# Low parts of the next stage's first two weight slots: VectorE in place of GpSimd at four changes of stage

## The chip, the cores and the metric

The kernel runs on one core of one Trainium2 chip. The metric is the time of one execution on the device in microseconds (us); lower is better. Engines are named as the profile names them: PE is TensorE (matmul), PEld its weight load, DVE is VectorE, ACT is ScalarE, POOL is GpSimd, SP is SyncE, whose queue issues the weight loads.

## The reference, cut to what matters

The input is 256 tokens of width 2048. Seven blocks follow one another: four with a layer norm behind each (SSD, FOX, MLA and S5 mixers), then a mixed self-attention, a cross-attention to a memory, and a gated feed-forward block (FFN), each of these with an RMS norm ahead of it. Each block projects its input with large weight matrices, does its own work between them and projects back, and the result is added to the residual:

```
h = layer_norm(ALPHA * h + mixer(h) , g, b)          # SSD, FOX, MLA, S5
x = x + mixed(rms_norm(x, g_mix)) @ w_out            # MIX
x = x + cross(rms_norm(x, g_cross), memory) @ w_co   # CROSS
x = x + ffn(rms_norm(x, g_ffn))                      # FFN, then a last rms_norm
```

All of it is float32. All weights together are some 590 MB, read once.

## The kernel before, in words

**Weights in slots.** The host lays all weights out as one stream of slots of 128 x 2048 float32 (1 MB; some are narrower). SP loads slot n into `raw`, a ring of six. A product of float32 accuracy is made of three cheaper ones: ACT rounds the slot to its high part `WH` (`split_high`, L687, a ring of four), DVE subtracts to get the low part `WL` (`split_low`, L695, a ring of six), and the activations are split likewise into `XH` and `XL` (or `YH` and `YL`). PE then adds up xh·wh + xh·wl + xl·wh (`products`, L728 to L730; `half_products`, L791 to L793, for the last products of a stage). The semaphores `hi_ready` and `lo_ready` count slots in their order, so the low part of slot n may only be announced behind that of slot n-1. `slots_used` counts the slots that PE has finished with; ACT waits for it before it overwrites a place of `WH`, SP before it overwrites one of `raw`.

**The change of a stage.** The last four slots of a stage hold its output projection. Its product is made in two halves of 128 tokens (tt = 0 and 1), each in four blocks of 512 columns (c = 0 to 3). `last_products` is PE's part, `last_splits` ACT's, `last_out` DVE's. For each half and block, DVE adds the product to the residual `acc` and takes its statistics (`add_half`: L821 and L825). After the four blocks of a half comes its normalization. `layer_norm` aggregates the statistics (L960), asks GpSimd for the power -0.5 (L966), makes a first pass over `acc` in two pieces (L970: minus mean, times gain), waits for the power and makes the second pass (L975), which announces `src_ready` once per piece. `rms_norm` aggregates, squares the mean (L987), adds (L989), waits for the power and makes one pass (L995). Then the normalized rows are turned for the next stage: PE transposes blocks of 4 x 128 columns (`turn_groups`, L881; q = 0 to 3 is the first half, 4 to 7 the second), ACT copies them to `XH` (`turn_high`, L891), and DVE subtracts to get `XL` (`turn_low`, L899).

**What PE does next.** `first_products` begins the next stage with the first two slots on the first half's 128 tokens alone (12 products each, 24 in all), each behind one more block of `XL` and behind `lo_ready` of its slot. Then it turns blocks 4 and 5 (behind `src_ready` of the second half), does the same two slots on the second half's tokens behind the `XL` of those blocks, turning 6 and 7 in between, and goes on with whole slots.

**Who makes which low part at the change.** With the last four slots at `slot` to `slot`+3, the next stage's first slots are `slot`+4, `slot`+5 and so on. ACT makes their high parts in `last_splits`: `slot`+4 ahead of the copies of blocks 0 and 1, `slot`+5 right behind these. DVE, in `last_out`, makes the low parts from `slot`+6 on, behind the second half's normalization. Those of `slot`+4 and `slot`+5 are made by GpSimd: `norm_powers` answers DVE's two requests for a power at a change of stage (L1002), and between the first answer and the second it calls `first_lows`, which waits for the first half's normalization (`src_ready`) and then subtracts each slot in two pieces of 128 x 1024 (`low_in_halves`, L711). At the entry of S5 it makes only the first slot there, and the second later.

**The order of the engines** is written out by hand: each engine has one instruction stream, and waits in it hold all that stands behind. Five of the calls of `norm_powers` name a slot: FOX, MLA, S5, CROSS and FFN. The calls of `last_out` with a following stage are those at the ends of SSD (next: FOX), FOX (next: MLA), MLA (next: S5), MIX (next: CROSS) and CROSS (next: FFN); in the last one DVE also has work of the cross-attention between the first half's additions.

Of the kernel before, what the change touches and what calls it, by code (L numbers as in the profile page):

```python
# [46 lines left out]
FOX_SLOT = SSD_GROUPS * 16 + 1  # L47
MLA_SLOT = FOX_SLOT + 4 * 20 + 1
S5_SLOT = MLA_SLOT + 9 + 4 * 12
CKV_SLOT = S5_SLOT + 64  # L50
MIX_SLOT = CKV_SLOT + 8
CROSS_SLOT = MIX_SLOT + 8 * 12
FFN_SLOT = CROSS_SLOT + 8
# [248 lines left out]
def wait(engine, sem, at, k=0):  # L302

    at = at.plus(k) if isinstance(at, At) else At(at + k)
    if at.it is not None:
        assert at.step + at.first > 0
        engine.wait_ge(sem, at.value())
    elif at.first > 0:
        engine.wait_ge(sem, at.first)
# [31 lines left out]
def program(nc, a, keep):  # L341
# [326 lines left out]
    def slot_width(n):  # L668

        i = n.first + n.step * (n.it is not None)  # L670
        if i < 4 or i < FOX_SLOT - 16 and (i - 1) % 16 >= 12:
            return SLOT // 2
        r = n.first + n.step - MIX_SLOT
        if not 0 <= r < CROSS_SLOT - MIX_SLOT:
            return SLOT
        return 4 * 384 if r < 8 or (r - 8) % 12 < 8 else 2 * N
# [12 lines left out]
    def split_low(dve, n, early=False):  # L689

        if n.it is None and (n.first >= SLOTS or (n.first in EARLY and not early)):
            return
        wait(dve, hi_ready, n, 1)
        at = slice(0, slot_width(n))
        nc.vector.tensor_tensor(WL[:, n.first % RING, at], raw[:, n.first % RING, at],  # L695
                                WH[:, n.first % PARTS, at].bitcast(F32), ALU.subtract).then_inc(lo_ready, 1)

    def first_lows(pool, slot, r):

        pool.wait_ge(src_ready, 4 * (r - 1) + 2)  # L700
        for n in range(slot, slot + (1 if slot == S5_SLOT else 2)):
            low_in_halves(pool, n)
# [110 lines left out]
    def add_half(dve, slot, tt, c):  # L813

        if tt == 0:
            half_count[0] += 1
            dve.wait_ge(half_done, half_count[0])
        else:
            dve.wait_ge(slots_used, slot + c + 1)
        at = acc[:, tt, c * N:c * N + N]  # L820
        ins = nc.vector.tensor_tensor(at, at, bank[c][:, :], ALU.add)  # L821
        if c % 2:
            ins.then_inc(free[c // 2], 1)
        dve.drain()
        nc.vector.bn_stats(stats[:, tt, c, :], at)  # L825
# [68 lines left out]
    def turn_low(dve, i, lo=0, hi=8):  # L894
        for q in range(lo, hi):
            tt, c = q // 4, 4 * (q % 4)
            dve.wait_ge(xh_ready, 8 * i + q + 1)
            at = (slice(None), slice(c, c + 4), slice(tt * P, tt * P + P))
            nc.vector.tensor_tensor(XL[at], bank[4 + q % 4][:, :].rearrange("p (k t) -> p k t", k=4),  # L899
                                    XH[at].bitcast(F32), ALU.subtract).then_inc(xl_ready, 1)  # L900
# [16 lines left out]
    def last_out(dve, slot, i, norm, begun=False, low_second=None, beside=None):  # L917

        if not begun:
            split_low(dve, At(slot + LEAD))  # L920
        for c in range(4):
            if beside is not None:
                beside(c)
            add_half(dve, slot, 0, c)
            if low_second is not None and c == 1:
                low_second()
        norm(dve, 0)
        for c in range(3):
            add_half(dve, slot, 1, c)
        if i is not None:  # L930
            turn_low(dve, i, 0, 2)
        add_half(dve, slot, 1, 3)
        norm(dve, 1)
        if i is not None:
            turn_low(dve, i, 2, 6)
            dve.wait_ge(lo_ready, slot + 3 + LEAD)
            split_low(dve, At(slot + 3 + LEAD))
            turn_low(dve, i, 6, 7)
            split_low(dve, At(slot + 4 + LEAD), True)
            turn_low(dve, i, 7, 8)  # L940
# [58 lines left out]
    def power(pool, count, lo=0, hi=TT):  # L999

        wait(pool, pow_asked, count)
        nc.gpsimd.tensor_tensor(powout[:, lo:hi], powin[:, lo:hi], con[:, C_NHALF:C_NHALF + hi - lo],  # L1002
                                ALU.pow).then_inc(pow_done, 1)

    def norm_powers(pool, slot=None, r=None):

        for tt in range(TT):
            served_pool[0] += 1
            power(pool, served_pool[0], tt, tt + 1)
            if tt == 0 and slot is not None:  # L1010
                first_lows(pool, slot, r)
# [10 lines left out]
    def load_norm(pool, r):  # L1022

        if r > 1:
            pool.wait_ge(src_ready, 4 * (r - 1))
        pool.dma_start(gain[:, :], a["gains"][r - 1, :].partition_broadcast(P)).then_inc(norm_loaded, 16)
        if r in LAYER_NORMS:
            pool.dma_start(offs[:, :], a["ln_b"][LAYER_NORMS.index(r), :].partition_broadcast(P)).then_inc(norm_loaded, 16)
# [507 lines left out]
    def ssd_pool(pool):  # L1536
        pool.wait_ge(dt_rows, 1)
        pool.dma_start(acs_dram, acsT).then_inc(acs_stored, 16)
        pool.wait_ge(acs_stored, 16)
        load_decay_rows(pool, At(0))  # L1540
        load_norm(pool, 1)
        with pool.Fori(1, SSD_GROUPS) as it:
            load_decay_rows(pool, At(0, 1, it))
            power(pool, At(0, 1, it))
        for tt in range(TT):
            power(pool, At(SSD_GROUPS + tt), tt, tt + 1)
        served_pool[0] += SSD_GROUPS + 1
# [1954 lines left out]
    @block.gpsimd  # L3502
    def _(pool):
        pool.dma_start(ident, a["con"][:, C_ID:C_ID + P]).then_inc(ident_loaded, 16)
        pool.wait_ge(x_loaded[1], 16)
        pool.dma_start(con[:, C_TRI:CONSTS], a["con"][:, C_TRI:CONSTS]).then_inc(params_loaded, 16)
        pool.dma_start(hrow[:, :], a["ssd_rows"].rearrange("o h -> (o h)").partition_broadcast(P)).then_inc(params_loaded, 16)
        pool.dma_start(hcol[:, :], a["ssd_cols"]).then_inc(params_loaded, 16)
        pool.dma_start(cw[:, :, :], a["ssd_taps"]).then_inc(params_loaded, 16)
        pool.dma_start(nw[:, :], a["ssd_norm"]).then_inc(params_loaded, 16)  # L3510
        pool.wait_ge(params_loaded, 80)
        ssd_pool(pool)
        pool.dma_start(fcol[:, :], a["fox_bias"]).then_inc(params_loaded, 16)
        norm_powers(pool, FOX_SLOT, 1)
        load_norm(pool, 2)
        pool.wait_ge(gate_rows, 1)
        pool.dma_start(cum_dram, cumT[:, :]).then_inc(cum_stored, 16)
        pool.wait_ge(cum_stored, 16)
        pool.wait_ge(cum_done, 1)
        pool.dma_start(cumk[:, 2:FOX_HEADS, :].rearrange("p h t -> p (h t)"),  # L3520
                       cum_dram[2:FOX_HEADS, :].rearrange("h t -> (h t)").partition_broadcast(P)).then_inc(cumk_loaded, 16)
        norm_powers(pool, MLA_SLOT, 2)
        load_norm(pool, 3)
        pool.dma_start(angi[:, :], a["positions"]).then_inc(params_loaded, 16)
        pool.dma_start(latw[:, :], a["lat_w"].rearrange("o h -> (o h)").partition_broadcast(P)).then_inc(params_loaded, 16)
        pool.dma_start(par5, a["s5_par"]).then_inc(par_loaded, 16)
        served_pool[0] += 1
        power(pool, served_pool[0], 0, 4)
        s5_powers(pool)
        pool.wait_ge(headl_ready, MIX_HEAD)  # L3530
        pool.dma_start(d5[:, :], a["s5_d"]).then_inc(s5_loaded, 16)
        pool.dma_start(bg5[:, :], a["s5_bglu"]).then_inc(s5_loaded, 16)
        nc.gpsimd.memset(bs5[:, :, :, :, :].rearrange("p x j s i -> p (x j s i)"), 0.0)
        nc.gpsimd.memset(cs5[:, :, :, :, :].rearrange("p x j n i -> p (x j n i)"), 0.0)
        nc.gpsimd.memset(halfpi[:, :], np.pi / 2)
        pool.drain().then_inc(zeroed, 1)
        norm_powers(pool, S5_SLOT, 3)
        s5_pool(pool)
        pool.wait_ge(bs_ready, 16)
        pool.wait_ge(csel_ready, 16)  # L3540
        load_norm(pool, 4)
        memory_pool(pool)
        mix_pool(pool)
        norm_powers(pool, CROSS_SLOT, 7)
        load_norm(pool, 8)
        norm_powers(pool, FFN_SLOT, 8)
        load_norm(pool, 9)
        pool.dma_start(fw[:, :, :], a["ff_taps"]).then_inc(fw_loaded, 16)
        norm_powers(pool)
# [72 lines left out]
```

## Time and profile before

| what | value |
|---|---|
| median of 3 runs | 3444.34 us (3444.27 to 3446.84) |
| the profiled execution, its own time | 3446.93 us |
| its span, first to last instruction | 3445.2 us |
| mean granted clock of TensorE | 0.991 |
| PE busy | 3351.3 us, 97% |
| DVE busy | 2385.9 us, 69% |
| ACT busy | 1547.8 us, 45% |
| POOL busy | 234.3 us, 7% |
| read from HBM | 590.84 MB |

The shares are means over the whole span. A change of stage lasts some 30 to 40 us, so what happens in one is read from the timeline of that stretch, engine by engine, and from the chain of waits there. In a timeline row the columns are start, duration, engine, source line, operation, what it writes from what it reads, the shape, how many instructions were merged, and in brackets the idle time of that engine just before with what ended it. A matmul's duration of 0.39 us is longer than the distance of 0.23 us to the next one, since they are pipelined. The queue view of the loads is not needed: no load and no queue is touched.

### The profile page before, as it was taken

The page shows a single profiled execution, that of the slowest core. Times are in us where ns is not written, and L with a number is a line of the kernel's source. Part 1 is how long each engine was busy: PE and PEld are TensorE (multiplying, and loading weights), DVE is VectorE, ACT ScalarE, POOL GpSimd, SP SyncE. Part 2 cuts the span into 40 slices and gives each one's busy share as a digit, 9 for nine tenths or more (in the row PEclk, how much of TensorE's full clock was granted, in tenths as well). Part 3 has the DMA queues.
Part 4 walks back from the last instruction along what each step waited for, and adds up shares of the span by engine and source line. Part 5 has one row for each costly group of instructions (what it writes and reads, how often), then busy time and mean ns, then how long its engine had stood idle before and what let it go on. Part 6 is the DMA issues. An engine that isn't in the chain of part 4 may idle for free.

```text
span 3445.2 us, 47802 instructions
## 1 busy us (share of the span) xinstructions
PE 3351.3 (97%) x18278; PEld 2905.9 (84%) x18278; DVE 2385.9 (69%) x3140; ACT 1547.8 (45%) x1909; POOL 234.3 (7%) x273
## 2 busy tenths in 40 slices
PE   8999999999999999999999999999998999999998
PEld 7888888878888878887999998899996888888886
DVE  6877777785555566666899967776657666556565
ACT  4444444444444444443687754444443444443342
POOL 0000000010000013630100000000001100000000
PEclk9999999999999999999999999999999999999999
DMA  6455555545554553443433356645544555555553
GB/s 243 170 184 183 183 183 183 208 163 188 178 177 173 182 189 125 174 155 124 155 116 119 125 198 225 201 156 177 175 157 156 197 183 193 185 188 189 184 191 113
DMA packets 90944, 598.39 MB, mean 174 GB/s; under 512 B 10768, under 2 KB 10848, under 8 KB 29728
## 3 DMA queue, kind: packets, MB, share of 16 engines
q1 hardware_dynamic: 83376, 557.88, 45.8%
q0 software_dynamic: 7408, 38.33, 3.2%
q8 instruction: 107, 1.75, 0.2%
q14 instruction: 53, 0.43, 0.0%
HBM read 590.84 MB, written 5.32 MB: 173 GB/s over the span
## 4 chain that ended last, share of the span: by engine, by line
PE 65%; issue 15%; DVE 12%; DVEq 4%; ACT 2%; DMA 1%; ACTq 0%; POOL 0%; POOLq 0%
PE banks L728 18%; PE banks L730 18%; PE banks L729 18%; DVE WL L695 3%; DVE xc L1421 1%; PE banks L746 1%; PE banks L748 1%; PE banks L747 1%; PE banks L1591 1%; DVEq L2662 1%; ACT WH L687 1%; DVE stats L825 1%; PE banks L1066 1%; DVEq L2652 1%; PE banks L3317 1%
## 5 line engine op out<-in xcount | busy, mean ns | idle before, releaser
L695 DVE TENSOR_TENSOR WL<-raw,WH 128x2048 fp32r<-128x2048 f32 (+2 forms) x565 | 1190.3, 2113 | 464.9 <-ACT WH L687 450.7
L687 ACT ACTIVATE WH<-raw 128x2048 fp32r<-128x2048 f32 (+2 forms) x575 | 1017.0, 1774 | 773.8 <-PE banks L730 681.8
L728 PE MATMUL banks<-WH,XH 128*128 128x512 f32 (+2 forms) x2784 | 1056.7, 380 | 24.4 <-POOL WL L711 8.5
L730 PE MATMUL banks<-WH,XL 128*128 128x512 f32 (+2 forms) x2784 | 1033.2, 371 | 0.0
L729 PE MATMUL banks<-WL,XH 128*128 128x512 f32 (+2 forms) x2784 | 1032.0, 371 | 0.0
L728 PEld LDWEIGHTS banks<-WH,XH 128*128 128x128 f32 x2784 | 526.1, 189 | 110.5 <-issue 21.7
L730 PEld LDWEIGHTS banks<-WH,XL 128*128 128x128 f32 x2784 | 525.8, 189 | 81.0
L729 PEld LDWEIGHTS banks<-WL,XH 128*128 128x128 f32 x2784 | 526.5, 189 | 77.8 <-issue 1.9
L728 PE MATMUL banks<-WH,YH 128*128 128x512 f32 x976 | 387.0, 397 | 2.3 <-DVE YL L2764 2.0
L730 PE MATMUL banks<-WH,YL 128*128 128x512 f32 x976 | 380.3, 390 | 0.0
L729 PE MATMUL banks<-WL,YH 128*128 128x512 f32 x976 | 380.2, 390 | 0.0
L746 PE MATMUL banks<-XH,WH 128*128 128x256 f32 x768 | 222.3, 290 | 1.6 <-DVE XL L899 1.6
L728 PEld LDWEIGHTS banks<-WH,YH 128*128 128x128 f32 x976 | 183.3, 188 | 44.3 <-issue 5.3
L748 PE MATMUL banks<-XL,WH 128*128 128x256 f32 x768 | 217.6, 283 | 0.0
L747 PE MATMUL banks<-XH,WL 128*128 128x256 f32 x768 | 217.6, 283 | 0.0
L730 PEld LDWEIGHTS banks<-WH,YL 128*128 128x128 f32 x976 | 183.2, 188 | 38.6
L729 PEld LDWEIGHTS banks<-WL,YH 128*128 128x128 f32 x976 | 183.4, 188 | 38.1 <-issue 1.7
L834 DVE TENSOR_TENSOR acc<-acc,banks 128x512 f32<-128x512 f32 x272 | 174.1, 681 | 44.3 <-PE banks L730 44.2
L1002 POOL TENSOR_TENSOR powout<-powin,con 128x1 f32<-128x1 f32 (+2 forms) x34 | 29.1, 856 | 1971.1 <-DVE powin L989 1115.7
L746 PEld LDWEIGHTS banks<-XH,WH 128*128 128x128 f32 x768 | 147.7, 192 | 5.9 <-issue 4.0
L747 PEld LDWEIGHTS banks<-XH,WL 128*128 128x128 f32 x768 | 147.7, 192 | 0.0
L748 PEld LDWEIGHTS banks<-XL,WH 128*128 128x128 f32 x768 | 147.4, 192 | 0.0
(442 smaller groups left out, 3570.7 us busy)
## 6 DMA issues: line engine op xcount, KB each, us to landing
raw<-in_stream SPq DMA_DIRECT2D x447, 1024.0 KB, 4.8
raw<-in_stream SPq DMA_DIRECT2D x68, 768.0 KB, 4.2
raw<-in_stream SPq DMA_DIRECT2D x60, 512.0 KB, 3.8
gain<-in_gains POOLq DMA_DIRECT2D x9, 1024.0 KB, 5.2
arow<-acs_scratch POOLq DMA_DIRECT2D x8, 1024.0 KB, 4.9
offs<-in_ln_b POOLq DMA_DIRECT2D x4, 1024.0 KB, 7.2
acc<-in_x SPq DMA_DIRECT2D x2, 1024.0 KB, 7.2
turns_scratch<-trig POOLq DMA_DIRECT2D x16, 128.0 KB, 2.4
```

The lines of the kernel that those rows point to most:

```text
L687: nc.scalar.activation(WH[:, n.first % PARTS, at], raw[:, n.first % RING, at], ACT.Copy).then_inc(hi_ready, 1)
L695: nc.vector.tensor_tensor(WL[:, n.first % RING, at], raw[:, n.first % RING, at], WH[:, n.first % PARTS, at].bitcast(F32), ALU.subtract).th ...
L728: nc.tensor.matmul(out, xh[:, k0 + k, at], wh[:, k, lo:hi], start=start, stop=False)
L729: nc.tensor.matmul(out, xh[:, k0 + k, at], wl[:, k, lo:hi], start=False, stop=False)
L730: ins = nc.tensor.matmul(out, xl[:, k0 + k, at], wh[:, k, lo:hi], start=False, stop=stop)
L746: nc.tensor.matmul(out, wh[:, k, at], XH[:, 4 * s + k, :], start=start, stop=False)
L747: nc.tensor.matmul(out, wl[:, k, at], XH[:, 4 * s + k, :], start=False, stop=False)
L748: ins = nc.tensor.matmul(out, wh[:, k, at], XL[:, 4 * s + k, :], start=False, stop=stop)
L825: nc.vector.bn_stats(stats[:, tt, c, :], at)
L834: ins = nc.vector.tensor_tensor(at, at, pairs[pair][tt][:, :], ALU.add)
L1066: ins = nc.tensor.matmul(bank[4 + c][:, e * 64:e * 64 + 64], em[:, c, e, :], xdt[:, c, e * 64:e * 64 + 64], start=True, stop=True)
L1421: ins = nc.vector.scalar_tensor_tensor(xc[:, k, j:T], b[:, 0:T - j], cwg[:, 3 - j, k:k + 1], xc[:, k, j:T], ALU.mult, ALU.add)
```

## The change

In `last_out`, after the additions of blocks 0 and 1 of the second half, DVE makes the low part of the next stage's first and second slot, unless the next stage is S5. GpSimd no longer makes them at four changes (into FOX, MLA, CROSS and FFN): `norm_powers` is called there without a slot and only answers the two requests for a power. S5's entry is as before.

```diff
@@ last_out @@
         norm(dve, 0)
         for c in range(3):
             add_half(dve, slot, 1, c)
+            if c < 2 and i is not None and slot + 4 != S5_SLOT:
+                split_low(dve, At(slot + 4 + c))
         if i is not None:
             turn_low(dve, i, 0, 2)
         add_half(dve, slot, 1, 3)
@@ the GpSimd stream @@
-        norm_powers(pool, FOX_SLOT, 1)
+        norm_powers(pool)
...
-        norm_powers(pool, MLA_SLOT, 2)
+        norm_powers(pool)
...
-        norm_powers(pool, CROSS_SLOT, 7)
+        norm_powers(pool)
         load_norm(pool, 8)
-        norm_powers(pool, FFN_SLOT, 8)
+        norm_powers(pool)
```

`split_low` waits for the slot's high part and subtracts the whole slot in one instruction:

```
    def split_low(dve, n, early=False):
        if n.it is None and (n.first >= SLOTS or (n.first in EARLY and not early)):
            return
        wait(dve, hi_ready, n, 1)
        at = slice(0, slot_width(n))
        nc.vector.tensor_tensor(WL[:, n.first % RING, at], raw[:, n.first % RING, at],
                                WH[:, n.first % PARTS, at].bitcast(F32), ALU.subtract).then_inc(lo_ready, 1)
```

`EARLY` holds the fourth slot of each stage (its first slot plus 3).

## Rows read from the trace of the kernel before

**Rows 1.** The page, part 1: busy us, share of the span, number of instructions.
```profile
PE 3351.3 (97%) x18278; PEld 2905.9 (84%) x18278; DVE 2385.9 (69%) x3140; ACT 1547.8 (45%) x1909; POOL 234.3 (7%) x273
```

**Rows 2.** The view of line L711; durations in ns; then who waited (us, times).
```profile
L711 POOL TENSOR_TENSOR WL<-raw,WH x20: 2342/2396/2422, 725.8 to 2686.5; 128x1024 fp32r<-128x1024 f32 x20
...
  PE banks L728: 8.5, 6
```

**Rows 3.** The chain of waits, entry of FOX: start us, us, what.
```profile
733.33 3.22 DVE acc L970
```

**Rows 4.** Timeline of DVE, entry of FOX, second half.
```profile
725.66 0.68 DVE L821 TENSOR_TENSOR acc<-acc,banks 128x512 f32<-128x512 f32 x1
...
727.02 0.67 DVE L821 TENSOR_TENSOR acc<-acc,banks 128x512 f32<-128x512 f32 x1
...
732.83 0.26 DVE L960 BATCH_NORM_AGGREGATE mv<-stats 128x2 f32<-128x24 f32 x1 [0.43 <-issue]
...
733.24 4.50 DVE L970 SCALAR_TENSOR_TENSOR acc<-acc,mv,gain 128x1024 f32<-128x1024 f32 x2
```

**Rows 5.** Timeline of POOL, entry of FOX.
```profile
725.82 9.64 POOL L711 TENSOR_TENSOR WL<-raw,WH 128x1024 fp32r<-128x1024 f32 x4 [3.41 <-DVE acc L975]
```

**Rows 6.** The view of line L970: durations in ns, shortest, median, longest.
```profile
L970 DVE SCALAR_TENSOR_TENSOR acc<-acc,mv,gain x16: 1272/1278/3300, 720.7 to 2171.1; 128x1024 f32<-128x1024 f32 x16
```

**Rows 7.** Timeline of DVE, end of CROSS, first half: a subtraction between two additions.
```profile
2664.66 2.28 DVE L695 TENSOR_TENSOR WL<-raw,WH 128x2048 fp32r<-128x2048 f32 x1
2666.86 0.68 DVE L821 TENSOR_TENSOR acc<-acc,banks 128x512 f32<-128x512 f32 x1
```

**Rows 8.** Timeline of ACT: high part of the next stage's second slot, FOX and FFN.
```profile
728.21 1.92 ACT L687 ACTIVATE WH<-raw 128x2048 fp32r<-128x2048 f32 x1
...
2682.19 1.92 ACT L687 ACTIVATE WH<-raw 128x2048 fp32r<-128x2048 f32 x1
```

**Rows 9.** Timeline of PE, entry of FOX: where it begins again after a wait.
```profile
735.61 0.47 PE L728 MATMUL banks<-WH,XH 128*128 128x512 f32 x1 [1.60 <-POOL WL L711]
...
739.16 0.98 PE L881 MATMUL banks<-con,acc 128*128 128x128 f32 x7 [0.56 <-DVE acc L975]
...
742.14 0.50 PE L728 MATMUL banks<-WH,XH 128*128 128x512 f32 x1 [1.90 <-DVE XL L899]
```

**Rows 10.** Timeline of DVE, entry of CROSS: L989 of the first and second half.
```profile
2611.74 0.16 DVE L989 SCALAR_TENSOR_TENSOR powin<-powin,mv 128x1 f32<-128x1 f32 x1
...
2619.15 1.27 DVE L899 TENSOR_TENSOR XL<-banks,XH 128x512 fp32r<-128x512 f32 x2
...
2622.56 2.26 DVE L989 SCALAR_TENSOR_TENSOR powin<-powin,mv 128x1 f32<-128x1 f32 x1
```

**Rows 11.** Timeline of PE, entry of CROSS.
```profile
2620.09 0.55 PE L728 MATMUL banks<-WH,XH 128*128 128x512 f32 x1 [2.73 <-POOL WL L711]
...
2624.94 0.47 PE L728 MATMUL banks<-WH,XH 128*128 128x512 f32 x1 [0.27 <-POOL WL L711]
...
2627.75 1.03 PE L881 MATMUL banks<-con,src 128*128 128x128 f32 x8
2629.89 0.50 PE L728 MATMUL banks<-WH,XH 128*128 128x512 f32 x1 [1.10 <-DVE XL L899]
```

**Rows 12.** Timeline of DVE, entry of FFN, second half.
```profile
2678.09 0.68 DVE L821 TENSOR_TENSOR acc<-acc,banks 128x512 f32<-128x512 f32 x1
...
2684.43 0.69 DVE L821 TENSOR_TENSOR acc<-acc,banks 128x512 f32<-128x512 f32 x1 [0.97 <-PE banks L793]
...
2686.69 2.25 DVE L989 SCALAR_TENSOR_TENSOR powin<-powin,mv 128x1 f32<-128x1 f32 x1
```

**Rows 13.** Timeline of PE, entry of FFN.
```profile
2691.87 1.04 PE L881 MATMUL banks<-con,src 128*128 128x128 f32 x8
2694.00 0.50 PE L728 MATMUL banks<-WH,XH 128*128 128x512 f32 x1 [1.08 <-DVE XL L899]
```

**Rows 14.** Windows, entry of FOX: us, busy by PE, PEld, DVE, ACT, POOL, PEclk, DMA share, GB/s.
```profile
743.00:746.30 3.30, 3.30 (x9) 2.54 (x8) 1.89 (x1) 0.00 (x0) 0.00 (x0) 0.50 1.00 415
```

## The prediction

> **What bounds the kernel now.** I read the page's first part, then the view of the line that the change takes away, then the chain of waits and the engines' timelines at one change of stage, and last the other three changes against it. The page says that TensorE (PE) is busy 97% of the span and VectorE (DVE) 69% [rows 1]: time that PE loses at a change of stage is not won back elsewhere, and DVE's average says nothing of what it does there. Twenty GpSimd (POOL) instructions of L711 make the low parts, each about 2.4 us for half a slot, and PE waited 8.5 us for them in six waits [rows 2]. Sixteen of them go; the four at S5's entry stay. Taken alone this is a gain of up to 8.5 us.
>
> The chain of waits speaks otherwise. At the entry of the FOX stage it does not pass through L711 but through DVE: the additions of the second half, then the first pass of the normalization, which stands there with 3.22 us [rows 3]. DVE's timeline shows why. The additions of the second half come every 1.36 us (727.02 - 725.66) and carry no idle time in brackets; the normalization then begins at 732.83, and its two L970 take 4.50 us [rows 4]. No addition in these rows waits for PE: DVE is behind, not PE. So in this stretch DVE is the bound, and PE's waits for POOL are in front of a later wait for DVE: after its 24 first products PE waits again for L975 and 1.90 us for the XL that follow it [rows 9].
>
> The two L970 are slow because of POOL. L970 takes 1278 ns in the median of 16, the longest 3300 [rows 6]; the long one begins while POOL still runs, and POOL's four pieces end at 725.82 + 9.64 = 735.46 [rows 5]. 733.24 + 3.30 = 736.54 is 1.08 us after that: it was held until POOL was through and then ran. The page "SBUF — State Buffer" of the Trainium skill (section "SBUF: two separate sides") says that a GpSimd instruction and a VectorE one with two SBUF inputs hold one port pair exclusively, each for its whole length; this trace agrees by the 3300 ns.
>
> **The change, part by part.**
>
> *Removed from POOL:* four pieces of L711 at each of four changes. What they cost DVE at FOX is 3300 - 1278 = 2.0 us [rows 6]. MLA repeats FOX, row for row within 0.1 us, so 2.0 there too. At CROSS and FFN the held instruction is L989, 2.26 and 2.25 us where the free one takes 0.16 [rows 10, 12]: 2.1 each. Gain on DVE's chain: 2.0 + 2.0 + 2.1 + 2.1 = 8.2 us. POOL's power (L1002) no longer stands behind L711; its result was needed only after L970, so this gives nothing beyond the 8.2. No DMA, and no instruction of the SP queue, moves. By that page's rule alone, the lock released and nothing else, the time would be 8.2 us shorter.
>
> *Added to DVE:* two whole-slot subtractions (L695) between the second half's additions, in each of four changes. The price is in the trace in the same surroundings: in CROSS an L695 stands between two additions and takes 2666.86 - 2664.66 = 2.20 us [rows 7]. Two make 4.4 us, all of it on the chain, since DVE has no idle time there. From below, the price is nothing only if DVE had 4.4 us of slack; it has not. From above it is 2.20 plus a wait for the high part: at FOX the second high part ends at 728.21 + 1.92 = 730.13 [rows 8], and DVE comes to it at 725.66 + 1.36 + 2.20 + 1.36 = 730.58, so there is no wait; at FFN it ends at 2684.11 [rows 8], DVE comes at 2678.09 + 4.92 = 2683.01 and waits 1.1 us. Behind that wait stand two additions and the XL for PE. But before, the last addition there waited 0.97 us for PE [rows 12], so the end of the additions moves by 4.4 us too: the XL start at 2683.01 + 1.10 + 2.20 + 1.36 = 2687.67, the last addition 1.19 later at 2688.86, against 2684.43.
>
> *FOX and MLA.* DVE's chain grows by 4.4 and shrinks by 2.0: L975 and the XL behind it come 2.4 us later, and PE, which now restarts at 742.14 on that XL [rows 9], restarts at 744.5. The 24 products before it start later as well: the XL of the first two blocks began three additions after 725.66, at 729.74, and now begin at 734.14; the first is there at 734.8 in place of 731.0. Twelve products take 2.99 us (735.61 to 739.16 - 0.56) [rows 9], 24 about 5.8; they end at 740.6, before L975's first half at 739.1 + 2.4 = 741.5. So 2.4 each, with 0.9 us of room.
>
> *CROSS.* DVE's chain grows by 4.4 - 2.1 = 2.3. PE's own chain is as long here: the XL begin at 2619.15 + 4.4 = 2623.55 [rows 10], the first is done at 2624.25, where PE started at 2620.09 [rows 11]; the 24 products end at 2630.05 and the transposes of the next blocks follow, 2.3 us later than 2627.75 [rows 11]. That is with the full clock. The gap before them grows from 2.73 us to 6.9, and in the present kernel the 12 products after the 2.73 took 4.58 us (2620.09 to 2624.94 - 0.27) [rows 11] instead of 2.99: 1.6 lost. With the same loss the 24 would end at 2631.65, 3.9 us later. Part of the slow stretch may lie in the gap itself. I take the middle, 3.1, and keep 2.3 and 3.9 as ends.
>
> *FFN.* The XL of 2687.67 is done at 2688.35; 24 products end at 2694.15, against transposes at 2691.87 [rows 13]: 2.3, and DVE's chain gives 4.4 - 2.1 = 2.3. The gap before is 3.1 us where there was none, longer than the 2.73 that brought a slow stretch in CROSS. Ends 2.3 and 3.9 again; I take 3.1.
>
> *The clock.* At FOX the granted clock was 0.50 (1.2 of 2.4 GHz) from 743.0 to 746.3 [rows 14], after PE had stood still 0.56 and 1.90 us around eight transposes; MLA has the same. Such a stretch costs 1.6 us as in CROSS. At FOX and MLA it can now come earlier, in the longer first gap, where DVE is waited for anyway: 0 to -1.6 each. I take -0.4 each, nearest to no change, since the waits before the restart stay as they are.
>
> **Sum:** 2.4 + 2.4 + 3.1 + 3.1 - 0.8 = +10.2 us. The profiled execution took 3446.93 us (span 3445.2), 2.6 above the median of 3444.34; its sum is 3457.1. Carried to the median it is 3454.5. Nothing later absorbs it: all four stages go on with PE as the bound.
>
> **Rivals.** (a) *Faster: the lows are what PE waits for.* The subtractions hide between the additions, PE finds both slots ready, and its six waits go: 8.5 us less [rows 2], 3435.8. For it stand those waits and the 9.6 us that POOL takes for what DVE does in 4.4. Against it: PE meets DVE's wait next, and DVE's additions have no gaps [rows 4]. It decides if DVE has 4.4 us idle before the normalization. In "Perfetto Trace Analysis" of the Trainium skill, section "Optimizing GPSIMD Operations", other engines are preferred since GpSimd is generally slower; the trace agrees on the piece (9.64 against 4.4) and shows no free time on the other engine. Chance 0.08.
> (b) *No change that can be told: the clock pays back.* The slow stretches of FOX and MLA fall wholly into the new gaps, and CROSS and FFN lose none: 2.4 + 2.4 + 2.3 + 2.3 - 3.2 = 6.2, so 3450.5. For it: PE does useful work at FOX up to 740.6 just before the restart. Against it: the waits just before the restart stay. Chance 0.22.
> (c) *Much slower: the longer gaps slow TensorE at every change.* A slow stretch more at each of the four, none absorbed: 9.4 + 4 x 1.6 = 15.8, so 3460.1. For it: gaps of 3.1 to 6.9 us where 2.73 sufficed. Against it: FOX and MLA have 0.9 us of room before DVE is waited for. "TensorE: Matmul & The Clock Gate" (Part 1) says that an idle TensorE falls back to half clock; the 0.50 in this trace agrees, and by it this case is the likely one. Chance 0.15.
> That the new subtractions do not run can be left out: the slots are not those that the early-out of `split_low` skips, and S5 is named in the condition.
>
> **Numbers.** The forecast has 0.55, with 3451 to 3458 as its own range. A measurement of this kernel tells about 0.2%, 6.9 us, from no change: slower means above 3451.2. Slower gets 0.52 of the forecast, all of (c) and 0.05 of (b), 0.72; same gets 0.03 and 0.17, 0.20; faster (a), 0.08. The range 3447 to 3461 reaches to (b) and (c) and leaves out (a) and the tails, some 0.18.
>
> **What would show it.** In the changed kernel's profile: no L711 before 1600 us and none after 2600; L970 at 1.28 us throughout and L989 at 0.16; two L695 among the second half's L821 with no idle time on DVE except about 1 us at FFN; PE's waits for L711 replaced by longer ones for XL L899 ahead of the first products; the restart after the transposes about 2.4 us later against the start of the second half's additions at FOX and MLA, and 2 to 4 at CROSS and FFN. Wrong it would be if DVE were idle between these additions, if L970 stayed long, or if the stages' ends took the delay back.

## The result, and the profile after

The changed kernel takes 3458.0 us in the median of 7 runs (3455.32 to 3459.88), the kernel before 3445.09 in 7 (3444.27 to 3446.84): a ratio of 1.0033, 95% interval 1.0024 to 1.0043, so slower, and by more than the 0.2% that can be told. The profiled execution is the fastest of the seven, 3455.32 us with a span of 3453.6, which is 8.4 us longer than the span before.

Part 1 of the page, to be read beside [rows 1]:

```profile
PE 3349.2 (97%) x18278; PEld 2904.5 (84%) x18278; DVE 2397.2 (69%) x3148; ACT 1548.2 (45%) x1909; POOL 196.1 (6%) x257
```

Eight instructions more on DVE and 11.3 us more of its time; POOL lost 38.2 us. PE does the same work, so the longer span is waiting.

The view of the line that made the low parts on POOL, and of the first pass of the layer norm (now L972), beside [rows 2] and [rows 6]; durations in ns, shortest, median, longest:

```profile
L711 POOL TENSOR_TENSOR WL<-raw,WH x4: 2366/2414/2427, 1636.6 to 1653.5; 128x1024 fp32r<-128x1024 f32 x4
...
L972 DVE SCALAR_TENSOR_TENSOR acc<-acc,mv,gain x16: 1274/1277/1281, 721.2 to 2173.1; 128x1024 f32<-128x1024 f32 x16
...
L991 DVE SCALAR_TENSOR_TENSOR powin<-powin,mv x10: 159/160/161, 2044.4 to 3446.0; 128x1 f32<-128x1 f32 x10
```

Only S5's four pieces are left, and no first pass is held any more: the longest one fell from 3300 ns to 1281, and the addition in the RMS norm is at 0.16 us everywhere. That much was won. DVE's timeline at the entry of FOX, beside [rows 4], shows what it was paid with:

```profile
726.16 0.68 DVE L821 TENSOR_TENSOR acc<-acc,banks 128x512 f32<-128x512 f32 x1
726.91 0.69 DVE L825 BATCH_NORM_STATS2 stats<-acc 128x6 f32<-128x512 f32 x1
727.53 2.27 DVE L695 TENSOR_TENSOR WL<-raw,WH 128x2048 fp32r<-128x2048 f32 x1
729.72 0.68 DVE L821 TENSOR_TENSOR acc<-acc,banks 128x512 f32<-128x512 f32 x1
...
734.66 1.27 DVE L899 TENSOR_TENSOR XL<-banks,XH 128x512 fp32r<-128x512 f32 x2
735.84 0.68 DVE L821 TENSOR_TENSOR acc<-acc,banks 128x512 f32<-128x512 f32 x1
...
738.15 2.47 DVE L972 SCALAR_TENSOR_TENSOR acc<-acc,mv,gain 128x1024 f32<-128x1024 f32 x2
740.70 2.48 DVE L977 SCALAR_TENSOR_TENSOR acc<-acc,powout,offs 128x1024 f32<-128x1024 f32 x2
```

The additions follow without a gap, and each subtraction stands between two of them for 729.72 - 727.53 = 2.19 us. The second pass begins 740.70 - 726.16 = 14.54 us after the first addition; before it began 12.16 us after 725.66 [rows 4], as DVE's timeline there has it:

```profile
737.82 2.48 DVE L975 SCALAR_TENSOR_TENSOR acc<-acc,powout,offs 128x1024 f32<-128x1024 f32 x2
```

That is +2.4.

PE's timeline there, beside [rows 9], and its windows, beside [rows 14]:

```profile
735.43 0.77 PE L728 MATMUL banks<-WH,XH 128*128 128x512 f32 x1 [4.40 <-issue]
...
743.55 1.04 PE L881 MATMUL banks<-con,acc 128*128 128x128 f32 x8
745.56 0.50 PE L728 MATMUL banks<-WH,XH 128*128 128x512 f32 x1 [0.97 <-DVE XL L899]
```

```profile
735.40:743.60 8.20, 8.17 (x25) 6.50 (x26) 7.53 (x10) 0.00 (x0) 1.65 (x2) 0.66 0.00 1
743.60:745.50 1.90, 0.99 (x9) 0.75 (x7) 1.46 (x4) 1.31 (x3) 0.99 (x2) 1.00 0.19 73
745.50:748.40 2.90, 2.84 (x12) 2.32 (x13) 2.80 (x3) 1.58 (x1) 0.00 (x0) 1.00 1.01 424
```

PE stands still for 4.40 us (the profile writes "issue"; the XL that it waits for ends at 735.35), and its 24 products then take 8.1 us at a mean granted clock of 0.66 in place of 5.8. The products behind the restart run at full clock, which before they did not. In this trace the slow stretch has moved.

At CROSS the gap is the longest, and at FFN DVE waits for a high part, as foreseen. PE at CROSS and DVE at FFN, beside [rows 11] and [rows 12]:

```profile
2625.91 0.76 PE L728 MATMUL banks<-WH,XH 128*128 128x512 f32 x1 [6.96 <-DVE XL L899]
...
2634.27 1.03 PE L881 MATMUL banks<-con,src 128*128 128x128 f32 x8
2636.28 0.50 PE L728 MATMUL banks<-WH,XH 128*128 128x512 f32 x1 [0.98 <-DVE XL L899]
```

```profile
2690.52 2.29 DVE L695 TENSOR_TENSOR WL<-raw,WH 128x2048 fp32r<-128x2048 f32 x1 [1.05 <-ACT WH L687]
```

To compare the four changes, the next table counts from DVE's first addition of the second half, in us, as the timelines of the two kernels give them: to its last addition, to PE's restart behind the transposes, and to PE's third slot of the next stage, where the change of stage is over.

| | FOX | MLA | CROSS | FFN | sum of differences |
|---|---|---|---|---|---|
| last addition, before -> after | 5.28 -> 9.69 | 5.28 -> 9.68 | 5.28 -> 9.68 | 6.33 -> 10.83 | |
| restart | 16.48 -> 19.40 | 16.45 -> 18.51 | 14.83 -> 19.65 | 15.90 -> 18.18 | +12.1 |
| third slot | 24.49 -> 25.83 | 24.38 -> 24.92 | 21.25 -> 26.06 | 22.32 -> 24.59 | +9.0 |

The four changes hold 9.0 of the profiled 8.4 us; the rest of the kernel gave back 0.6. From restart to third slot FOX and MLA regain 1.6 and 1.5: before, the slow stretch lay there.

### The profile page after: what moved, and what is told of

It reads as the page before. It is cut to its first block, busy times and chain, and to the rows that moved or that the text cites. A ratio compares the mean times of both kernels' runs of the same rounds, so it can differ in the third digit from the quotient of the medians.

```text
span 3453.6 us, 47786 instructions
## 1 busy us (share of the span) xinstructions
PE 3349.2 (97%) x18278; PEld 2904.5 (84%) x18278; DVE 2397.2 (69%) x3148; ACT 1548.2 (45%) x1909; POOL 196.1 (6%) x257
## 4 chain that ended last, share of the span: by engine, by line
PE 76%; DVE 12%; issue 5%; DVEq 4%; ACT 2%; ACTq 0%; POOL 0%; DMA 0%; POOLq 0%
PE banks L728 21%; PE banks L730 21%; PE banks L729 21%; DVE WL L695 4%; DVE xc L1423 1%; PE banks L1593 1%; PE banks L746 1%; PE banks L748 1%; PE banks L747 1%; DVEq L2664 1%; PE banks L1068 1%; DVEq L824 1%; PE banks L791 1%; DVEq L2654 1%; PE banks L792 1%
## 5 line engine op out<-in xcount | busy, mean ns | idle before, releaser
L695 DVE TENSOR_TENSOR WL<-raw,WH 128x2048 fp32r<-128x2048 f32 (+2 forms) x573 | 1208.6, 2115 | 467.3 <-ACT WH L687 452.3
```

## The experiments

The theory: DVE is the bound of a change of stage, its chain grew by 4.4 us and lost 2.0 to 2.1 at each, and on top comes TensorE's clock, which falls in the gaps. The rivals are named in the expectations.

**Half of the changes at a time.** The condition in `last_out`, with `norm_powers` given its slot again where the change is left out:

```diff
-            if c < 2 and i is not None and slot + 4 != S5_SLOT:
+            if c < 2 and slot + 4 in (FOX_SLOT, MLA_SLOT):
```

> The change at FOX and MLA alone; CROSS and FFN stay with GpSimd. If the length of VectorE's chain decides (theory): 4.4 more and 2.0 less at each, so PE's restart comes about 2.4 us later at both, +3 to +6 us against the kernel before, with the slow stretches of TensorE's clock as the spread. If the whole loss lay at CROSS and FFN, where PE's own products start late (rival 1): within 1 us of before. Per stage in the trace, from the last quarter's products to the third slot: +2.4 at each by the theory, about 0.8 if the slow stretch moves into the gap.

The other half has (CROSS_SLOT, FFN_SLOT).

> The change at CROSS and FFN alone. Theory: 2.3 us of VectorE's chain at each, and more where the longer gap of PE slows its clock: +5 to +8 us against before. With the run at FOX and MLA alone it should add up to the whole, about 12 us. If the loss is one thing at one place (rival 1), one of the two runs shows it nearly whole.

Measured: FOX and MLA alone 3449.91 us, ratio 1.001 (1.0001 to 1.0019), +4.2 against the median of before in that comparison (3445.67); CROSS and FFN alone 3453.27, ratio 1.0021 (1.0012 to 1.003), +7.6. Together 11.8, near the whole. The loss is not in one place; by the medians CROSS and FFN carry two thirds, where PE's own products are late as well. Rival 1 falls.

**DVE's chain made longer.** Behind each subtraction:

```diff
                 split_low(dve, At(slot + 4 + c))
+                dve.drain()
+                nc.vector.tensor_reduce(mstats[:, 0, 0, 0:1], gain[:, :], axis=AX.X, op=ALU.max)
+                dve.drain()
```

> Each of the eight subtractions on VectorE is followed by a second instruction of like length that serves nothing (a maximum over 2048 columns, some 2.2 us). If VectorE's chain sets the end of each change of stage one to one (theory): 8 x 2.2 us less the 1.1 us that VectorE waits for the high part at FFN, so +16 to +18 us against the changed kernel, some 3474 to 3477. If the loss is PE's gap and clock, not the chain's length (rival 2): the clock is already low in the gap, so well under +10. If the subtractions have slack (rival 3): none.

Measured: 3478.63 us, 20.6 above the changed kernel (some 20 when each is taken against the kernel before of its own comparison), a little more than expected. DVE's timeline at FOX says why:

```profile
727.19 2.27 DVE L695 TENSOR_TENSOR WL<-raw,WH 128x2048 fp32r<-128x2048 f32 x1
729.55 2.29 DVE L933 TENSOR_REDUCE mstats<-gain 128x1 f32<-128x2048 f32 x1
731.91 0.69 DVE L821 TENSOR_TENSOR acc<-acc,banks 128x512 f32<-128x512 f32 x1
```

With its drains the addition costs 731.91 - 727.19 - 2.19 = 2.5 us. From DVE's first to its last addition the four changes grew by 5.07, 5.45, 5.10 and 3.95 us against the changed kernel (FFN swallows its wait for the high part), 19.6 in sum, and the restarts by 19.6 too. In sum that is one to one; that it is so exact is luck, for change by change the restarts moved by 4.2, 5.4, 4.4 and 5.6. The rest is mostly the 24 first products: in this trace they took 0.9 and 0.7 us less than in the changed kernel's trace at FOX and CROSS, and 1.9 more at FFN. There is no slack between these additions, and rivals 2 and 3 fall.

**The XL ahead of the second subtraction.** PE gets its first products earlier, DVE's chain stays as long:

```diff
         for c in range(3):
             add_half(dve, slot, 1, c)
+            if early and c == 1:
+                turn_low(dve, i, 0, 2)
             if early and c < 2:
                 split_low(dve, At(slot + 4 + c))
-        if i is not None:
+        if i is not None and not early:
             turn_low(dve, i, 0, 2)
```

(`early` is the condition of the change.)

> The changed kernel with the XL of the first two blocks ahead of the second subtraction, so that PE's first products start some 3.5 us earlier and VectorE's chain keeps its length. Theory: FOX and MLA restart as late as in the changed kernel (2.4 us behind before); CROSS and FFN, where PE's products came late, gain 0 to 1.6 each from the shorter gap; so 1 to 4 us faster than the changed kernel and still 8 to 10 us slower than before. Rival 2 (the gap ahead of the first products and its clock are the loss): back to before within 2 us.

Measured: 3462.54 us, 4.5 slower than the changed kernel (4.0 when each is taken against the kernel before of its own comparison); in the traces the third slots of the four changes hold 3.2 of it. Here both the theory and rival 2 were wrong: each expected a gain. PE's timeline at FOX and the window behind its restart:

```profile
740.59 1.97 PE L881 MATMUL banks<-con,acc 128*128 128x128 f32 x8 [4.35 <-DVE acc L980]
743.58 0.79 PE L728 MATMUL banks<-WH,XH 128*128 128x512 f32 x1 [1.02 <-DVE XL L899]
```

```profile
743.50:749.00 5.50, 5.42 (x13) 4.16 (x14) 2.82 (x3) 1.49 (x1) 0.00 (x0) 0.50 0.91 366
```

The 24 products began early, at full clock, and then PE stood still for 4.35 us in front of the transposes. The restart came 18.86 us after DVE's first addition, 0.5 earlier than in the changed kernel, but behind it the granted clock was 0.50, 1.2 GHz: restart to third slot took 8.9 us instead of 6.4. DVE's chain, not PE's start, sets the restart; and a gap right before the restart is dearer than one before products that wait for DVE anyway. In the changed kernel the late products had been a cover for the slow clock.

**TensorE kept at work in the gaps.** Transposes of the identity into a bank that nobody holds, ahead of the first products:

```diff
         wait(pe, free[pair], claims.claim(pair))
+        keep_busy(pe, pairs[pair][0][:, 0:P], {1: 35, 2: 40, 6: 28, 7: 24}.get(i, 0))
```

> The changed kernel with TensorE kept at work in the gap ahead of the first products (35, 40, 28 and 24 transposes of the identity at FOX, MLA, CROSS and FFN, into a free bank). If the clock is only part of the loss (theory): the 24 first products run at full clock, CROSS and FFN lose 2.3 instead of 3 to 5 each, FOX and MLA still restart 2 to 2.4 us late because of VectorE's chain; some 2 to 4 us faster than the changed kernel at CROSS and FFN, but the slow stretch may come after the restart at FOX and MLA instead, at 1.6 each; 3452 to 3458 in all. If the clock in that gap is the whole loss (rival 2): 3446 or less.

Measured: 3457.58 us, the same as the changed kernel. The 24 products at CROSS now take 5.6 us, and its restart is 17.02 us after the first addition, 2.2 later than before, no longer 4.8. But at FOX the restart came behind 1.90 us of waiting and ran slow: the stretch moved, as the expectation held possible. At MLA the same 1.90 us brought none (granted clock 1.00 over 1247.6 to 1250.6 us). So the second gap, between the transposes of blocks 4 and 5 and the restart, was filled too, first in the kernel before:

```diff
         turn_groups(pe, i, source, 4, 6)
+        if i in (1, 2, 6, 7):
+            wait(pe, free[1 - pair], At(claims.used[1 - pair]))
+            keep_busy(pe, pairs[1 - pair][0][:, 0:P], 13 if i < 3 else 6)
```

> The kernel before with the same transposes and nothing else. Theory on the clock: the slow stretches after the restart at FOX and MLA go, 1.6 us each, -2 to -4 us against before. Rival 5: no change.

Measured: 3443.32 us, ratio 0.9995 (0.9986 to 1.0004). The time alone tells nothing; the trace does at FOX. Windows there, behind the restart:

```profile
741.10:744.20 3.10, 3.03 (x14) 2.48 (x15) 2.81 (x3) 0.66 (x1) 0.00 (x0) 1.00 0.96 388
```

Full clock where [rows 14] has 0.50. The restart stands as before (16.48 us behind DVE's first addition), the third slot comes at 22.91 instead of 24.49. At MLA it comes at 22.93 instead of 24.38, but that shows nothing of the transposes: a slow stretch stood earlier there, among the first products (granted clock 0.50 over 1233.5 to 1236.7 us), and in the run with CROSS and FFN alone, where MLA is as before and has no transposes, the third slot came at 22.89 as well. Now both fillings in the changed kernel:

> The changed kernel with TensorE kept at work in both gaps: ahead of the first products and between the transposes of blocks 4 and 5 and the restart. Against the kernel before with the second of these (3443.3) this leaves the length of VectorE's chain alone: theory 2.4 + 2.4 + 2.3 + 2.3 = 9.4 us more, some 3452 to 3454, and in the trace no slow stretch within the four changes. If the clock made most of the changed kernel's loss (rival 2): 3448 or less. If the transposes themselves hold the restart back (rival 6): 3457 or more, with the restart later than 2.4 us against VectorE's first addition of the second half.

Measured: 3454.64 us, ratio 1.0026 (1.0016 to 1.0036), 11.3 above the kernel before with the second filling (the two were measured in different comparisons, whose kernels before differ by 0.5). PE's timeline at FOX:

```profile
740.75 1.09 PE L885 MATMUL banks<-con,acc 128*128 128x128 f32 x8 [0.92 <-DVE acc L981]
741.68 1.58 PE L872 MATMUL banks<-con 128*128 128x128 f32 x13
743.74 0.50 PE L728 MATMUL banks<-WH,XH 128*128 128x512 f32 x1 [0.48 <-DVE XL L903]
```

The fillers end 0.48 us before the XL is there, so they hold nothing back, and rival 6 falls. With full clock the restarts come 2.4, 2.1, 2.2 and 2.3 us later than before, against 2.4, 2.4, 2.3 and 2.3 by the chain: 8.9 us in sum against 9.4. Rival 2, that the clock is most of the loss, falls. Of the 11.3 some 2 lie outside the four changes.

**A third way to share the work.** DVE makes one piece, right behind the first half's normalization, POOL the other three behind it, and ACT makes the second slot's high part ahead of its first copies:

```diff
         norm(dve, 0)
+        if i is not None and slot + 4 != S5_SLOT:
+            first_piece(dve, slot + 4)
...
-        pool.wait_ge(src_ready, 4 * (r - 1) + 2)
-        for n in range(slot, slot + (1 if slot == S5_SLOT else 2)):
-            low_in_halves(pool, n)
+        pool.wait_ge(piece_ready, pieces[1])
+        low_in_halves(pool, slot, (1,))
+        low_in_halves(pool, slot + 1)
```

> A third way: VectorE makes only the first half of the first slot's low part, right behind the first half's normalization, GpSimd the other three pieces behind it, and ScalarE makes the second slot's high part ahead of its copies of the first two blocks. Theory: VectorE's chain grows by 1.2 us and loses the 2.0 to 2.1 us for which GpSimd held it at the second normalization, as the three pieces end before it: 0.9 us earlier at each of the four, so -3 to -5 us against before, if no slow stretch is added. If GpSimd's pieces hold VectorE in the additions as well (rival 4): L821 or L825 longer than 0.7 us and no gain.

Measured: 3444.36 us, ratio 0.9995 (0.9986 to 1.0004): 1.2 less than before, not told from no change by the time, where 3 to 5 were expected. Timelines of POOL and DVE at FOX:

```profile
725.19 7.32 POOL L726 TENSOR_TENSOR WL<-raw,WH 128x1024 fp32r<-128x1024 f32 x3 [4.54 <-DVE WL L714]
```

```profile
723.89 1.22 DVE L714 TENSOR_TENSOR WL<-raw,WH 128x1024 fp32r<-128x1024 f32 x1
725.03 0.68 DVE L836 TENSOR_TENSOR acc<-acc,banks 128x512 f32<-128x512 f32 x1
...
732.25 2.53 DVE L991 SCALAR_TENSOR_TENSOR acc<-acc,mv,gain 128x1024 f32<-128x1024 f32 x2
```

POOL ends at 732.51, when the first pass has just begun, and that pass takes 2.53 us, not 4.50. The additions beside POOL's three pieces are at 0.67 to 0.69 us as ever: rival 4 falls. The theory of the hold is thus seen from the other side. Counted from DVE's first addition the third slots come 9.3 us sooner in sum; the piece ahead of that addition takes back 4 x 1.14 us, and of the 4.8 that are left the profiled execution keeps 2.5 (span 3442.7). Part of the rest lies in S5, where from 1960 to 2000 us its granted clock is 0.91, and 1.00 in the kernel before.

PE at FOX and the window behind its restart show one thing more:

```profile
739.19 0.50 PE L743 MATMUL banks<-WH,XH 128*128 128x512 f32 x1 [1.90 <-DVE XL L914]
```

```profile
739.10:742.10 3.00, 2.91 (x13) 2.37 (x14) 2.83 (x3) 0.68 (x1) 0.00 (x0) 1.00 0.93 358
```

The same 1.90 us of waiting as in the kernel before [rows 9], and no slow stretch behind it.

**With the fillers, and with more at CROSS.** The same transposes as above on top; then also 24 ahead of CROSS's first products, which ran slow there.

> The three-piece kernel with TensorE kept at work between the transposes of blocks 4 and 5 and the restart (13 transposes of the identity at FOX and MLA, 6 at CROSS and FFN). If the slow stretch behind the restart comes from the idle time around these transposes (theory on the clock): 1.6 us less at FOX and MLA each against the three-piece kernel, 0 to 1.6 at CROSS and FFN, -2 to -5 in all. If the clock does not follow this idle time (rival 5): no change, or up to 1 us slower where the transposes are longer than the gap.

> The three-piece kernel with the transposes ahead of the restart, and 24 more ahead of the first products at CROSS, where these ran slow. Theory on the clock: 1.6 us less at CROSS, 3438 to 3440. If the slow stretch only moves behind the restart there: no change, 3440.

Measured: 3440.08 us, ratio 0.9984 (0.9975 to 0.9993), and 3439.46, ratio 0.9981 (0.9972 to 0.999). Both beat both kernels, the second by 6.6 us against before in its comparison and by some 18 against the changed one. Its restarts come 14.17, 14.46, 12.75 and 13.36 us after DVE's first addition, 2.0 to 2.5 sooner than before, of which 1.14 goes for DVE's piece ahead of that addition. The two are not told apart by the time; in the traces the restart at CROSS stands at 12.75 us with the 24 transposes, at 13.88 without them. PE at FOX:

```profile
738.20 1.09 PE L901 MATMUL banks<-con,acc 128*128 128x128 f32 x8 [0.56 <-DVE acc L1001]
741.19 0.50 PE L743 MATMUL banks<-WH,XH 128*128 128x512 f32 x1 [0.48 <-DVE XL L919]
```

Against the three-piece kernel without fillers, in the same comparison, the first of the two gains 4.3 us. The traces find 1.5 of it at the four changes, all at MLA (third slot at 20.89 instead of 22.42); where the rest lies is not shown. Taken over all traces, ten restarts stand behind 1.90 us of waiting: eight ran into a slow stretch, two did not (the three-piece kernel at FOX, the kernel with fillers ahead of the first products at MLA). With thirteen transposes there, at FOX and MLA, none of eight did. So rival 5, that the clock does not follow this idle time, has little left, but the wait alone does not bring the slow stretch each time.

## Why the prediction was right, point by point

**The bound.** DVE's chain was named as what sets the restart, and PE's waits for POOL as standing in front of a later wait for DVE. The doubled work (19.6 us in the chain, 19.6 in the restarts, in sum), the early XL (no gain) and the run with both fillings (8.9 us later at full clock, 9.4 by the chain) show it. The 8.5 us of [rows 2] went and were paid back: PE now waits 4.4 to 7.0 us for XL ahead of its first products at FOX and CROSS.

**The price.** 2.20 us for a subtraction between additions was 2.19. The chain to the last addition grew by 4.4, 4.4, 4.4 and 4.5 us, as summed. The 1.1 us for the high part at FFN was 1.05, and it did not reach the end of the additions, as argued. One reading was off without consequence: 731.0 is where PE began its first products before; the XL that they need was there at 730.4.

**The hold by POOL.** 2.0 and 2.1 us were forecast to go; the first pass is at 1.28 us and L989's successor at 0.16. What "SBUF — State Buffer" of the Trainium skill (section "SBUF: two separate sides") says, that a GpSimd instruction holds the port pair that it shares with VectorE for its whole length, is borne out by these numbers. The release of DVE alone, 8.2 us, is less than half of the 17.6 that the moved work costs.

**The sizes.** To the third slot the prediction had 2.0, 2.0, 3.1 and 3.1 us; the profiled execution has 1.3, 0.5, 4.8 and 2.3, in sum 9.0 against 10.2. That the sum fits better than its terms, which are off by -0.7, -1.5, +1.7 and -0.8, is luck. What was off is the clock, and at MLA the chain as well. At FOX the slow products outlasted DVE's chain by 0.5 us, but the slow stretch behind the restart went (-1.6, of which 0.4 had been taken). At MLA it went as well, and the chain grew by 2.1 instead of 2.4, since 0.42 us of "issue" ahead of the second aggregation were there before and not after. At CROSS the 24 products took 8.4 us, 2.6 more than at full clock, above the upper end that had been set by one stretch of 1.6. At FFN a gap of 3.25 us brought no slow stretch: the granted clock stayed at 1.00 over the 24 products.

```profile
2694.80:2700.60 5.80, 5.73 (x26) 4.73 (x27) 4.75 (x8) 0.00 (x0) 0.55 (x1) 1.00 0.05 21
```

Where a slow stretch falls differs from trace to trace, though. The run with CROSS and FFN alone has the same code there, and its 24 products at FFN, behind a gap of 3.23 us, ran partly slow:

```profile
2691.70:2698.80 7.10, 7.04 (x24) 5.73 (x25) 6.05 (x10) 0.00 (x0) 1.40 (x3) 0.76 0.03 14
```

There CROSS lost 3.6 and FFN 3.7 us to the third slot, both between the ends 2.3 and 3.9 of the prediction; in sum that is 7.2, and 7.1 in the changed kernel.

**The median.** 12.9 us against the forecast 10.2: 3458.0, inside the range and at the upper end of the forecast's own 3451 to 3458. The profiled execution is 2.7 below the changed kernel's median and that of before 1.8 above its own, so the traces show 4.5 us less than the medians. Where these lie was not tried. That slow stretches outside the four changes differ from trace to trace is seen, for example in S5, whose code the change leaves alone and where these windows of the kernel before and of the changed one differ in the clock:

```profile
1960.00:2000.00 40.00, 36.68 (x310) 36.14 (x309) 27.69 (x46) 25.10 (x51) 2.68 (x5) 1.00 0.52 189
```

```profile
1960.00:2000.00 40.00, 36.67 (x297) 35.53 (x296) 26.83 (x45) 23.16 (x50) 2.65 (x5) 0.96 0.51 187
```

**The rivals.** (a) fell with DVE's gapless additions. (b) was half true: the slow stretches of FOX and MLA did move, to the 24 products behind the new gaps, but CROSS, where (b) had 2.3, lost 4.8. (c) did not come: slow stretches stood behind the new gaps at FOX, MLA and CROSS, hidden or nearly hidden at the first two, since there the slow products had DVE to wait for, and FFN had none. At FOX with the early XL the granted clock was 0.50, 1.2 GHz, behind a gap of 4.35 us; "TensorE: Matmul & The Clock Gate" of the Trainium skill (Part 1) says that an idle TensorE falls back to half clock, and the trace agrees. By that page (c) was the likely case. The length of a gap alone did not decide: behind 3.25 us at FFN the granted clock was 1.00 in the changed kernel, behind 3.23 us 0.76 in the run with CROSS and FFN alone.

## What to carry to other kernels

Work moved to a faster engine lengthens the kernel if that engine sets the end of the stretch: 2.2 us on DVE's chain cost more than 4.8 us beside it on POOL, and POOL only had to be done before DVE's next instruction with two SBUF inputs. Before a wait is removed, look for the wait behind it; here it was some 4 us further on, for another engine. Where a gap of TensorE can't be closed, ask what runs behind it: slow products that are through before a later wait ends cost nothing, slow products behind the last wait cost time. Transposes that filled the last gap bought some 1.5 us where the stretch behind it had been slow (FOX in the kernel before, MLA in the three-piece kernel), and nothing where it had not.

## What the runs showed of the hardware that was not expected

Starting TensorE earlier made the kernel slower by 4.5 us, and the traces show 3.2 of it at the four changes. At FOX the same 24 products, at full clock instead of at 0.66, were followed by 4.35 us of standing still, and behind the restart the granted clock was 0.50 for 5.5 us (restart to third slot 8.9 us in place of 6.4). And with thirteen transposes, 1.58 us, in the gap ahead of the restart the granted clock behind it was 1.00 at FOX, where with 1.90 us of idle time it had been 0.50; over all traces that idle time was followed by a slow stretch in eight cases of ten, the transposes in none of eight.
